# Head squares and one head sum moved by a weight panel, two waits in place of one, and activation tables loaded ahead of the last eviction

### Which function is being tuned?

```python
h = rms_norm_2(x, g_mix_norm[l]) * (1.0 + sc1[:, None]) + sh1[:, None]
proj = h @ w_in[l]
q_lat, kv_lat, k_pe, qd, kd, vd = jnp.split(proj, SPLITS, axis=-1)
q = (rms_norm_2(q_lat, g_q_lat[l]) @ w_q_b[l]).reshape(B, S, MLA_HEADS, MLA_NOPE + MLA_ROPE)
q_nope = rms_norm_2(q[..., :MLA_NOPE], g_mla_q_nope[l])
q_pe = rope(rms_norm_2(q[..., MLA_NOPE:], g_mla_q_pe[l]), positions)
kv = (rms_norm_2(kv_lat, g_kv_lat[l]) @ w_kv_b[l]).reshape(B, S, MLA_HEADS, MLA_NOPE + MLA_V)
k_nope = rms_norm_2(kv[..., :MLA_NOPE], g_mla_k_nope[l])
k_pe = rope(rms_norm_2(k_pe, g_mla_k_pe[l])[:, :, None, :], positions)
o_mla = causal_dense_attention(q_mla, k_mla, v_mla, (MLA_NOPE + MLA_ROPE) ** -0.5)
qd = rope(rms_norm_2(qd.reshape(B, S, DIL_HEADS, DIL_HEAD_DIM), g_dil_q[l]), positions)
kd = rope(rms_norm_2(kd.reshape(B, S, DIL_HEADS, DIL_HEAD_DIM), g_dil_k[l]), positions)
o_dil = dilated_attention(qd, kd, vd)
```

### What does the change do?

The squares of head tiles 0 and 1 move from behind panel w_kd 0 to behind w_qd 3. The sum of tile 9 moves from behind w_q_b 2 to behind w_q_b 3. The sum of tile 0 waits for the query latents, and that of tile 2 for the key-value latents, in place of one wait of tile 0 for the latter; the banks are taken in the order 5, 7, 6 (bank 6 held the roots of the key-value latents, bank 7 their sums). Where the Exp table follows a stage, its load is issued when the last panel is reached, ahead of that panel's eviction; this holds in two stages, the projections of the first stack's attention and of the second's.

```diff
@@ gemm_split, ScalarE
                     if i == joined:
                         middle.scalar(eng, ("main",))
+                    if rooted == "exp" and i == len(jobs) - 1:
+                        nc.scalar.activation(core.warm, core.ones[:, 0:1], ACT.Exp)
                     for item, step in leading.get((ph.name, j), ()):
...
-                if rooted:
-                    nc.scalar.activation(core.warm, core.ones[:, 0:1], ACT.Exp if rooted == "exp" else ACT.Sqrt)
+                if rooted is True:
+                    nc.scalar.activation(core.warm, core.ones[:, 0:1], ACT.Sqrt)
@@ HeadNorms
-    BANKS, RING = (5, 6, 7), 4
+    BANKS, RING = (5, 7, 6), 4
...
-            if n == 0:
-                pe.wait_ge(*self.begun)
+            if n in (0, 2):
+                pe.wait_ge(*self.begun[n // 2])
@@ head_steps
-    return {("w_qd", 3): [("gain", 0)], ("w_kd", 0): each("square", 0, 1), ("w_kd", 1): both(0, 1) + each("square", 2, 3),
+    return {("w_qd", 3): [("gain", 0)] + each("square", 0, 1), ("w_kd", 1): both(0, 1) + each("square", 2, 3),
...
-            ("w_q_b", 2): each("sum", 9) + each("square", 10) + each("wide", 0, 1),
-            ("w_q_b", 3): each("spread", 0, 1) + each("sum", 10) + each("square", 11) + each("wide", 2, 3),
+            ("w_q_b", 2): each("square", 10) + each("wide", 0, 1),
+            ("w_q_b", 3): each("spread", 0, 1) + each("sum", 9, 10) + each("square", 11) + each("wide", 2, 3),
@@ build
-                                  core.sb(s2, "head_small", [P, 2, 192]), 4, (KP[:, 1, :], KP[:, 0, :]), KS.ready)
+                                  core.sb(s2, "head_small", [P, 2, 192]), 4, (KP[:, 1, :], KP[:, 0, :]), (QS.ready, KS.ready))
                 for at_, todo in head_steps().items():
-                    woven[at_] = [(heads, step) for step in todo] + woven.get(at_, []) if at_ == ("w_kd", 0) else \
-                        woven.get(at_, []) + [(heads, step) for step in todo]
+                    woven.setdefault(at_, []).extend((heads, step) for step in todo)
```

### Where does the old version spend its time?

One profiled execution on the slowest core, in us unless ns is written; L12 is line 12 of the kernel. 1 busy time (PEld: TensorE's weight loads), 2 busy tenths in 40 slices (PEclk: granted clock), 3 DMA queues, 4 the chain that ended last, 5 costly groups with the idle time before them and its releaser, 6 DMA issues. The chain is left out here.

```text
span 2796.5 us, 66710 instructions
## 1 busy us (share of the span) xinstructions
PE 2635.1 (94%) x29396; PEld 2288.1 (82%) x29396; DVE 1809.7 (65%) x2877; ACT 1173.5 (42%) x1833; POOL 34.2 (1%) x46
## 2 busy tenths in 40 slices
PE   8999989999999999788888888999999999999998
PEld 4977989999998799577777776888877776788887
DVE  6656775655547865688888867745666546576632
ACT  5227443222223644555555435432334457444421
POOL 0011000000000000000000000000000000000000
PEclk9999989999999999899999999999999999999999
DMA  7420224434342333300011122655522120232332
GB/s 270 136 91 30 99 72 133 131 122 132 124 140 65 124 107 106 112 12 28 28 39 36 31 66 69 213 174 185 181 89 72 38 65 9 81 100 98 96 91 85
DMA packets 87698, 271.10 MB, mean 97 GB/s; under 512 B 9378, under 2 KB 13602, under 8 KB 87332
## 3 DMA queue, kind: packets, MB, share of 16 engines
q1 hardware_dynamic: 84004, 259.24, 28.4%
q10 hardware_dynamic: 3456, 8.39, 0.9%
HBM read 251.34 MB, written 16.25 MB: 96 GB/s over the span
## 5 line engine op out<-in xcount | busy, mean ns | idle before, releaser
L769 DVE TENSOR_TENSOR weights_low<-raw_weights,weights_high 128x1024 fp32r<-128x1024 f32 (+2 forms) x299 | 331.9, 1111 | 593.5 <-ACT weights_high L725 592.7
L725 ACT ACTIVATE weights_high<-raw_weights 128x1024 fp32r<-128x1024 f32 (+2 forms) x299 | 288.5, 966 | 825.4 <-PE psum L269 805.4
L269 PE MATMUL psum<-mixed_high,weights_high 128*128 128x384 f32 (+2 forms) x1240 | 327.1, 340 | 10.3 <-ACT pool_u L1373 4.9
L269 PE MATMUL psum<-mixed_low,weights_high 128*128 128x384 f32 (+2 forms) x1240 | 323.3, 339 | 3.3 <-DVE mixed_low L1942 2.6
L269 PE MATMUL psum<-mixed_high,weights_low 128*128 128x384 f32 (+2 forms) x1240 | 325.1, 339 | 0.0
L269 PEld LDWEIGHTS psum<-mixed_high,weights_high 128*128 128x128 f32 x1240 | 225.4, 189 | 15.9 <-issue 7.7
L269 PE MATMUL psum<-mlp_in_high,weights_high 128*128 128x512 f32 x592 | 231.9, 392 | 4.9 <-DVE weights_low L769 3.0
L269 PEld LDWEIGHTS psum<-mixed_low,weights_high 128*128 128x128 f32 x1240 | 225.0, 189 | 7.9 <-DVE mixed_low L1942 4.6
L269 PE MATMUL psum<-mlp_in_high,weights_low 128*128 128x512 f32 x592 | 230.4, 389 | 0.0
L269 PE MATMUL psum<-mlp_in_low,weights_high 128*128 128x512 f32 x592 | 228.1, 390 | 2.2 <-DVE mlp_in_low L1355 2.2
L269 PEld LDWEIGHTS psum<-mixed_high,weights_low 128*128 128x128 f32 x1240 | 225.7, 189 | 1.9
(11 more groups left out here) (653 smaller groups left out, 5406.7 us busy)
## 6 DMA issues: line engine op xcount, KB each, us to landing
raw_weights<-in_mlp_w SPq DMA_DIRECT2D x104, 512.0 KB, 4.4
mod_space<-in_ada SPq DMA_DIRECT2D x56, 512.0 KB, 3.7
pool_u<-in_ada SPq DMA_DIRECT2D x56, 512.0 KB, 3.9
raw_weights<-in_w_up SPq DMA_DIRECT2D x44, 512.0 KB, 3.2
raw_weights<-in_mlp_w SPq DMA_DIRECT2D x48, 256.0 KB, 3.4
work<-in_ada SPq DMA_DIRECT2D x21, 512.0 KB, 5.1
raw_weights<-in_w_down SPq DMA_DIRECT2D x16, 512.0 KB, 3.6
raw_weights<-in_w_in SPq DMA_DIRECT2D x12, 512.0 KB, 4.1
```

What stands on the lines that cost most here:

```text
L269: last = nc.tensor.matmul(out[:, a, :] if wide else out, weights, x[:, at, t0:t1], start=first, stop=final)
L725: nc.scalar.activation(halves_of(ph, j)[0], raw_of(ph, j), ACT.Copy).then_inc(high.sem, 1)
L769: nc.vector.tensor_tensor(lo, raw_of(ph, j), hi.bitcast(F32), ALU.subtract).then_inc(split.sem, 1)
```

### What were the times without the change?

| what | value |
|---|---|
| median of three runs | 2800.78 us |
| profiled execution, its own time | 2798.27 us |
| its span in the trace | 2796.5 us |
| TensorE matmul busy | 2635.1 us, 94% |
| TensorE weight load busy | 2288.1 us, 82% |
| VectorE busy | 1809.7 us, 65% |
| ScalarE busy | 1173.5 us, 42% |
| DMA, mean over the span | 97 GB/s |

### What was predicted before the run?

The prediction took TensorE (94% busy) to bound the kernel; gains of 8.6 + 1.0 + 2.8 = 12.4 us gave 2788.5 us, range 2783 to 2795, with 0.74 for faster by over 0.3%.

### What happened to the run time?

Run time went down by 0.53%.

The changed kernel takes 2787.27 us (median, 2785.15 to 2789.11) beside 2802.76 us for the kernel before in the same job: a ratio of 0.9947 with a 95% interval of 0.9934 to 0.9959, that is 14.9 us less (11.5 to 18.5); the medians themselves are 15.5 us apart. What follows accounts for these 11.0 us.

What follows compares the result with a forecast made beforehand.

Steps and rivals of the forecast that it cites:

- Wait and clock, forecast 3.6 and 5.0 us: Behind the second key panel: closing TensorE's 3.59 us hole also keeps the clock up, shrinking 10.3 us by about 5.0 us.
- The squares delay the rounding of the third key panel by 1.1 us, hidden: On ScalarE: squares run one panel earlier, delaying this rounding about 1.1 us; two head sums before that panel should hide it.
- The sum of tile 9 moved one panel later, forecast 1.0 us: Its 1.27 us wait for its square goes; the next sum meets the widened norms slightly early, so 1.0 us is counted.
- The table loads, forecast 2.8 us: At two stage ends: loads moved ahead of the last eviction fall into ScalarE's wait, gaining about 1.5 and 1.3 us.
- The sum of 12.4 us: Whole kernel: 8.6 us for wait and clock, 1.0 for the moved sum, 2.8 for the table loads; nearly all reaches the end.

### Why was the prediction right?

**The main cause.** Most of the gain comes from one hole in TensorE's order that closes. Behind the second key panel the first head sum waited for the key-value latents, though only a later head uses the PSUM bank that these hold. TensorE stood idle for 3.59 us, and the 10.3 us behind that ran at a granted clock of 0.50 to 0.52, the lower of its two levels. From the second key panel to the fourth the trace before takes 26.45 us and the trace after 17.67 us: 8.78 us of the 11.0 us that lie between the two traces. With the split wait, the banks and the squares alone this stretch was again 17.67 us. The whole times are too coarse to rank the parts: of the 14.9 us (11.5 to 18.5) these alone gave 5.0 us (2.2 to 7.8), the table loads alone 5.6 us (1.7 to 9.5). The ranking rests on the traces.

**Wait and clock, forecast 3.6 and 5.0 us.** Right, and the split between the two was tested: with 13 needless matmuls in the hole and the wait left as it was, the stretch took 21.54 us, with a granted clock of 1.00 behind the wait. So 4.9 us were the clock's and 3.9 us the wait's. In all three traces that keep the hole empty the clock falls behind it, in none of the four others. At the low level matmuls of 512 columns start 0.43 us apart (2188.78 and 2189.21 us in the trace before), once the clock is back 0.23 us (2192.18 and 2192.41 us). The Trainium skill ("TensorE: Matmul & The Clock Gate", section "What's actually happening") says that a clock gate sets TensorE's rate by how busy it has been of late, and that there are two states, 1.2 and 2.4 GHz. The traces agree with it in this stretch: low behind the empty hole, full behind the filled one.

**Which part does it.** The prediction took the split wait and the earlier squares of the first two head tiles together and didn't say what either is worth. With the split wait alone the stretch took 18.55 us and the clock stayed up; with the squares alone 26.93 us, as they delay the latents that the sum still waits for. So the wait does 7.9 us, and the squares remove the last 0.9 us.

**The squares delay the rounding of the third key panel by 1.1 us, hidden.** Right: the rounding starts 1.04 us later in the stretch, and that panel's first product follows the head sums with no idle time in the trace after.

**The sum of tile 9 moved one panel later, forecast 1.0 us.** 0.74 us came: its wait of 1.27 us went, but the next step then waited 0.51 us for the widened norms, as ScalarE still waited 2.35 us for the same reciprocal. The prediction had named this and counted it somewhat too small. What the prediction left out here is the clock: in two of the six traces that have this 1.27 us hole the clock fell behind it and 1.6 us more were lost. In the trace before it did not, so the 11.0 us hold nothing of this; the medians may.

**The table loads, forecast 2.8 us.** Right: TensorE's gaps at the two stage ends shrank by 1.50 and 1.26 us in the whole change, and by 1.50 and 1.27 us with the loads moved alone. At the second stage end the kernel before has, behind a ScalarE eviction that ends at 2283.04 us:

```profile
2283.07 1.28 ACT L760 ACT_TABLE_LOAD   x1
2284.36 0.20 ACT L760 ACTIVATE norm_smalls<-constants 128x1 f32<-128x1 f32 x1
```

The first matmul of the attention starts at 2284.91 us. Load and one-column activation together cost 1.5 us. The Trainium skill ("ScalarE: Activation LUTs", section "What ACT_TABLE_LOAD costs") gives a load of 1283 ns and a drain of about 1380 ns beside it, 2.66 us in all. By that page the two loads would have been worth 5.3 us, an estimate from its figure. The trace has the 1.28 us load, but no drain of that size at either stage end; the gaps decide for 2.8 us.

**What the sum left out.** Two effects of some size nearly cancel in this trace: the second attention began at a clock of 1.00 in place of 0.68 and gained 1.13 us, and the output projection behind it lost 1.62 us to the low clock. The windows of the attention's start, before and then after:

```profile
2284.90:2290.20 5.30, 5.29 (x26) 3.38 (x26) 1.86 (x9) 2.08 (x8) 0.00 (x0) 0.68 0.31 99
```

```profile
2273.40:2278.70 5.30, 5.21 (x32) 2.83 (x34) 2.64 (x13) 2.98 (x12) 0.00 (x0) 1.00 0.31 99
```

The first did not come with the table loads alone, nor with any other part alone: the clock there was 0.68 in all six other traces. The sum of 12.4 us thus stands beside 11.0 us between the traces and 14.9 us (11.5 to 18.5) by the whole times. The 3.9 us between these two are not put down to any stage: the executions of the kernel before alone spread over 9 us, and the traced one is 4.5 us below their median. That the forecast of 2788.5 us lies within 1.3 us of the measured 2787.27 us is partly luck: the forecast started from a median of 2800.78 us for the kernel before, which two more runs raised to 2802.76 us, and its sum is 3.1 us less than the 15.5 us between the medians; the two nearly cancel.

### What carries over to other kernels?

A wait in front of a batch of steps should be only as strong as the first step needs: ask of each buffer and bank who uses it first, and put the owner that comes late last in the ring. A hole in TensorE's order can cost more than twice its length (here 8.8 us for 3.6 us of idle time), as the granted clock can fall behind it; look at the clock behind every idle row of TensorE, in more than one trace. A table load belongs into a wait that its engine has anyway.

### What did the runs show of the hardware?

The same short idle time does not always lead to the same clock. The first case is the 1.27 us of idle time before the sum of tile 9. Windows behind it, in the kernel before and then in the kernel with the filled hole:

```profile
2221.20:2224.00 2.80, 2.74 (x16) 2.47 (x17) 0.69 (x1) 2.48 (x5) 0.00 (x0) 1.00 0.14 46
```

```profile
2215.40:2219.00 3.60, 3.54 (x17) 3.02 (x18) 0.69 (x1) 2.48 (x5) 0.00 (x0) 0.79 0.11 36
```

From this sum to that of tile 10 it took 4.60 us before, and 4.58 to 4.59 us with the loads alone and with the two edits that split the wait. It took 6.17 us with the filled hole and 6.19 us with the squares alone, whose granted clock was 0.80 from 2221.10 to 2225.00 us: 1.6 us more in each. After the whole change this hole is gone.

The second case lies further on. At the start of the output projection TensorE is idle for 1.74 us in the trace before and in the trace after. Timeline of the kernel before, then of the kernel after:

```profile
2372.44 0.91 PE L643 MATMUL psum<-constants 128*128 128x128 f32 x6 [1.74 <-PEq L2356]
...
2374.97 0.40 PE L269 MATMUL psum<-mix_split_high,ahead_low 128*128 128x512 f32 x1
```

```profile
2359.82 0.91 PE L643 MATMUL psum<-constants 128*128 128x128 f32 x6 [1.74 <-PEq L2358]
...
2361.97 0.63 PE L269 MATMUL psum<-mix_split_high,ahead_low 128*128 128x512 f32 x1
```

After the change these matmuls take 0.63 us and not 0.40, for 3 us or so. The time from the second to the third rounded panel of this projection was 3.02 us before, and 3.01, 3.01 and 3.00 us with the loads alone, the filled hole and the squares alone; it was 4.65 us after, and 4.63 and 4.61 us with the two edits that split the wait. So some 1.6 us were given back in all three traces with the split wait and in none of the four others. What the earlier hole has to do with a clock 190 us later no run shows. Seven traces, one of each kernel, can't exclude chance in either case.

The time of an execution goes with its mean granted clock. Twenty-five executions of the kernel before on one chip ran from 2794.19 us at 0.978 to 2808.55 us at 0.974. Differences of 2 to 5 us between kernels are therefore better read from stretches of the traces than from medians.
